# Stick-breaking attention: from log-space sums by matmul to a sigmoid times a running product by a VectorE scan

### What is the reference?

```python
def stick_breaking_attention(q, k, v):        # q, k, v: 4 heads x 1024 positions x 128
    for i in range(n_blocks):                 # 8 blocks of 128 queries
        n_keys = (i + 1) * 128
        z = q[block i] @ k[:n_keys].T * scale
        lf = where(mask, log_sigmoid(-z), 0.0)        # mask: key strictly before query
        rev = inclusive_sum_from_the_right(lf)        # over the keys of each query
        w = exp(where(mask, z + rev, -inf))
        out[block i] = w @ v[:n_keys]
```

### Which lines change?

The queries now lie on the partitions. There are 32 steps, one for each head and block of 128 queries, in each head from the longest row of keys (1024) to the shortest (128). The logits of a step fill up to two banks. ScalarE takes two sigmoids of them: `stay`, the sigmoid of -z, and `take`, that of z. VectorE forms the running product of `stay` from the right by `tensor_tensor_scan` (multiply, then a minimum with the same operand) and multiplies it by `take`. TensorE transposes the weights 128 columns at a time into PSUM, ScalarE copies them to SBUF, and the values are accumulated in 128x128 matmuls. The matmuls with the triangle and with the all-ones matrix, `lfsum`, and the Abs, Exp and Ln passes are gone; the table load written by hand ahead of the stage is gone too.

```diff
-SB_STEPS = []
-for _b in range(TT - 1, -1, -1):
-    for _h in (1, 0):
-        _q0 = max(_b * P, _h * 512)
-        if _q0 < (_h + 1) * 512:
-            SB_STEPS.append((_b, _q0, (_h + 1) * 512 - _q0, _q0 == _b * P))
+SB_STEPS = [(head, i) for head in range(SH) for i in range(TT - 1, -1, -1)]
 NSB = len(SB_STEPS)
+QG = 4
 LN_EXP_SET = 6
-ZB = 4
 
 
...
-                   [("lfsum", [P, 2, T], F32), ("wgt", [P, 2, 512], F32), ("on1", [P, 2, MW], F32)])
+                   [("sbw", [P, 2, T], F32), ("sbwT", [P, 2, T], F32)],
+                   [("pad_b", [P, 2, T], F32), ("on1", [P, 2, MW], F32)])
...
-                   [("pad_c", [P, SH, T], F32), ("lt", [P, 3, 512], F32), ("sp", [P, 3, 512], F32)])
+                   [("pad_c", [P, SH, T], F32), ("stay", [P, 2, T], F32), ("take", [P, 2, T], F32)])
...
+        def sb_group(n):
+
+            head, i = SB_STEPS[n]
+            return head, i // QG, 2 * head + 1 - i // QG
+
+        def sb_last(n):
+
+            return 0 <= n < NSB and SB_STEPS[n][1] % QG == 0
 
...
             link(pool.memset(negm[:], 0.0))
             link(pool.affine_select(out=negm[:], in_=negm[:], compare_op=ALU.is_gt, fill=-BIG, base=0,
-                                    pattern=[[1, P]], channel_multiplier=-1))
+                                    pattern=[[-1, P]], channel_multiplier=1))
...
-            def head_out(head):
-                act.wait_ge(sem("av_ready"), (head + 1) * NSB)
-                for h in range(2):
-                    act.activation(A["hth_a"][:, head, h * 512:(h + 1) * 512], bank(4 + 2 * (head % 2) + h), ACT.Copy
-                                   ).then_inc(sem("sbo_hi"), 1)
-
-            load_ln_exp()
-
-            for head in range(SH):
-                for i in range(NSB + 1):
-                    n = head * NSB + i
-                    if i < NSB:
-                        b, q0, w, diag = SB_STEPS[i]
-                        lt = C["lt"][:, n % 3, 0:w]
-                        act.wait_ge(sem("z_ready"), n + 1)
-                        if n >= 3:
-                            act.wait_ge(sem("sp_ready"), n - 2)
-                        link(act.activation(lt, PS[:, n % ZB, 0:w], ACT.Abs))
-                        link(act.activation(lt, lt, ACT.Exp, scale=-1.0))
-                        act.activation(lt, lt, ACT.Ln, bias=1.0).then_inc(sem("l_ready"), 1)
-                    if i >= 1:
-                        m = n - 1
-                        b, q0, w, diag = SB_STEPS[i - 1]
-                        act.wait_ge(sem("r_ready"), m + 1)
-                        if m >= 2:
-                            act.wait_ge(sem("av_ready"), m - 1)
-                        act.activation(B["wgt"][:, m % 2, 0:w], PS[:, m % ZB, 0:w], ACT.Exp).then_inc(sem("wgt_ready"), 1)
-                    if i == 3 and head:
-                        head_out(head - 1)
-            head_out(SH - 1)
+            def shares(n):
+                head, i = SB_STEPS[n]
+                w = (i + 1) * P
+                act.wait_ge(sem("z_ready"), n + 1)
+                if n >= 2:
+                    act.wait_ge(sem("left_ready"), n - 1)
+                act.activation(C["stay"][:, n % 2, 0:w], banks(2 * (n % 2))[:, 0:w], ACT.Sigmoid, scale=-1.0
+                               ).then_inc(sem("stay_ready"), 1)
+                if n >= 2:
+                    act.wait_ge(sem("sbw_ready"), n - 1)
+                act.activation(C["take"][:, n % 2, 0:w], banks(2 * (n % 2))[:, 0:w], ACT.Sigmoid
+                               ).then_inc(sem("take_ready"), 1)
+
+            def weights_out(n):
+                w = (SB_STEPS[n][1] + 1) * P
+                act.wait_ge(sem("wt_ready"), n + 1)
+                if n >= 2:
+                    act.wait_ge(sem("av_ready"), n - 1)
+                act.activation(B["sbwT"][:, n % 2, 0:w], banks(4)[:, 0:w], ACT.Copy).then_inc(sem("wt_out"), 1)
+
+            def group_out(n):
+                head, half, g = sb_group(n)
+                act.wait_ge(sem("av_ready"), n + 1)
+                act.activation(A["hth_a"][:, head, half * 512:(half + 1) * 512], bank(6 + g % 2), ACT.Copy
+                               ).then_inc(sem("sbo_hi"), 1)
+
+            for n in range(NSB + 5):
+                if n < NSB:
+                    shares(n)
+                if 2 <= n < NSB + 2:
+                    weights_out(n - 2)
+                if sb_last(n - 4):
+                    group_out(n - 4)
             for c in range(4):
                 advance(CH["wo", 1, c])
...
-            lfsum = B["lfsum"]
-
-            def head_lo(head):
-                for h in range(2):
-                    dve.wait_ge(sem("sbo_hi"), 2 * head + h + 1)
-                    q = slice(h * 512, (h + 1) * 512)
-                    dve.tensor_tensor(A["htl_a"][:, head, q], bank(4 + 2 * (head % 2) + h), A["hth_a"][:, head, q].bitcast(F32),
-                                      ALU.subtract).then_inc(sem("sbo_lo"), 1)
-
-            for head in range(SH):
-                for i, (b, q0, w, diag) in enumerate(SB_STEPS):
-                    n = head * NSB + i
-                    s = C["sp"][:, n % 3, 0:w]
-                    dve.wait_ge(sem("l_ready"), n + 1)
-                    if n >= 3:
-                        dve.wait_ge(sem("r_ready"), n - 2)
-                    dve.scalar_tensor_tensor(out=s, in0=PS[:, n % ZB, 0:w], scalar=0.0, in1=C["lt"][:, n % 3, 0:w],
-                                             op0=ALU.max, op1=ALU.add).then_inc(sem("sp_ready"), 1)
-                    dve.wait_ge(sem("sp_ready"), n + 1)
-                    if i == 3 and head:
-                        head_lo(head - 1)
-                    if b == 0:
-                        continue
-                    new, old = lfsum[:, b % 2, :], lfsum[:, (b + 1) % 2, :]
-
-                    last = [m for m in range(n) if SB_STEPS[m % NSB][0] % 2 != b % 2]
-                    if last:
-                        dve.wait_ge(sem("r_ready"), last[-1] + 1)
-                    d = P if diag else 0
-                    if diag:
-                        ins = dve.tensor_copy(new[:, q0:q0 + P], s[:, 0:P])
-                    if w > d:
-                        ins = dve.tensor_tensor(new[:, q0 + d:q0 + w], old[:, q0 + d:q0 + w], s[:, d:w], ALU.add)
-                    ins.then_inc(sem("sum_ready"), 1)
-                    dve.wait_ge(sem("sum_ready"), SUMS(n))
-            head_lo(SH - 1)
+            def group_low(n):
+                head, half, g = sb_group(n)
+                dve.wait_ge(sem("sbo_hi"), g + 1)
+                q = slice(half * 512, (half + 1) * 512)
+                dve.tensor_tensor(A["htl_a"][:, head, q], bank(6 + g % 2), A["hth_a"][:, head, q].bitcast(F32),
+                                  ALU.subtract).then_inc(sem("sbo_lo"), 1)
+
+            for n in range(NSB + 5):
+                if n < NSB:
+                    w = (SB_STEPS[n][1] + 1) * P
+                    stay, left = C["stay"][:, n % 2, :], hb[:, n % 2 * T:(n % 2 + 1) * T]
+                    dve.wait_ge(sem("stay_ready"), n + 1)
+                    dve.tensor_tensor_scan(out=left[:, 0:w - 1][:, ::-1], data0=stay[:, 1:w][:, ::-1], data1=stay[:, 1:w][:, ::-1],
+                                           initial=1.0, op0=ALU.mult, op1=ALU.min).then_inc(sem("left_ready"), 1)
+                    dve.wait_ge(sem("left_ready"), n + 1)
+                    dve.wait_ge(sem("take_ready"), n + 1)
+                    if n >= 2:
+                        dve.wait_ge(sem("wt_ready"), n - 1)
+                    dve.tensor_tensor(B["sbw"][:, n % 2, 0:w], C["take"][:, n % 2, 0:w], left[:, 0:w], ALU.mult
+                                      ).then_inc(sem("sbw_ready"), 1)
+                if sb_last(n - 4):
+                    group_low(n - 4)
...
             def logits(n):
-                head, i = divmod(n, NSB)
-                b, q0, w, diag = SB_STEPS[i]
-                if n >= ZB:
-                    pe.wait_ge(sem("wgt_ready"), n - ZB + 1)
-                ins = pe.matmul(PS[:, n % ZB, 0:w], kT[:, head, b * P:(b + 1) * P], qT[:, head, q0:q0 + w], start=True,
-                                stop=not diag, skip_group_check=True)
-                if diag:
-                    ins = pe.matmul(PS[:, n % ZB, 0:P], ident[:], negm[:], start=False, stop=True, skip_group_check=True)
-                ins.then_inc(sem("z_ready"), 1)
-
-            def remainders(n):
-
-                head, i = divmod(n, NSB)
-                b, q0, w, diag = SB_STEPS[i]
-                pe.wait_ge(sem("sp_ready"), n + 1)
-                d = P if diag else 0
-                ins = pe.matmul(PS[:, n % ZB, 0:w], nuinc[:], C["sp"][:, n % 3, 0:w], start=False, stop=w == d,
-                                skip_group_check=True)
-                if w > d:
-                    before = [m for m in range(head * NSB, n) if SB_STEPS[m % NSB][0] == b + 1 and
-                              SB_STEPS[m % NSB][1] // 512 == q0 // 512]
```

(68 more changed lines are left out.)

### Where does the old version spend its time?

The page is one execution under the profiler, slowest core; times in us unless marked ns, Lnnn a source line. Parts: engine busy times, 40 slices in busy tenths (PEclk is TensorE's granted clock), DMA queues, the critical chain, the costliest instruction groups (busy, mean ns, idle before and its releaser), DMA issues.

```text
span 1537.9 us, 20329 instructions
## 1 busy us (share of the span) xinstructions
PE 1277.1 (83%) x7753; PEld 1034.5 (67%) x7753; DVE 886.3 (58%) x1534; ACT 621.9 (40%) x1163; POOL 204.6 (13%) x148
## 2 busy tenths in 40 slices
PE   3798995998698749999249999879998986799990
PEld 3676774655598648888139999755555975688770
DVE  3659979987522457777572135333443234577775
ACT  4431121134602326666332323446764031466650
POOL 1000000000000015665000000000000000365530
PEclk9799998999899869999759999989999997799995
DMA  7311200000230339999651010000003231699978
GB/s 276 83 31 27 56 28 28 1 1 14 111 109 34 133 125 373 380 378 341 248 196 40 29 49 22 1 1 1 1 1 116 91 120 45 229 377 374 369 252 328
DMA packets 90617, 208.23 MB, mean 135 GB/s; under 512 B 24693, under 2 KB 56439, under 8 KB 80536
## 3 DMA queue, kind: packets, MB, share of 16 engines
q1 hardware_dynamic: 57312, 158.35, 28.3%
q0 software_dynamic: 17856, 33.59, 5.9%
q10 hardware_dynamic: 15352, 14.98, 2.8%
HBM read 189.04 MB, written 49.28 MB: 155 GB/s over the span
## 4 chain that ended last, share of the span: by engine, by line
PE 71%; DVE 9%; DMA 8%; ACT 6%; issue 5%; SPq 0%; ACTq 0%; POOL 0%; DVEq 0%; POOLq 0%
PE PS L1365 8%; PE PS L1366 8%; PE PS L1367 8%; PE PS L1517 6%; PE PS L1505 3%; PE PS L1506 3%; PE PS L1507 3%; PE PS L1576 3%; PE PS L1486 3%; DMA yg<-ybuf 3%; PE PS L1342 3%; PE PS L1598 2%; PE PS L1600 2%; PE PS L1599 2%; DMA ybuf<-ysb,idx 2%
## 5 line engine op out<-in xcount | busy, mean ns | idle before, releaser
L1365 PE MATMUL PS<-whi,hth_a 128*128 128x256 f32 x768 | 218.9, 285 | 18.2 <-DVE htl_a L1261 12.6
L509 POOL DMA_INDIRECT xg<-hn,idx x62 | 64.2, 1036 | 1232.8 <-DVE idx L1101 1108.2
L1366 PE MATMUL PS<-wlo,hth_a 128*128 128x256 f32 x768 | 217.4, 283 | 0.0
L1367 PE MATMUL PS<-whi,htl_a 128*128 128x256 f32 x768 | 216.8, 282 | 0.0
L560 ACT ACTIVATE whi<-wraw 128x2048 fp32r<-128x2048 f32 (+1 forms) x81 | 153.2, 1896 | 131.2 <-PE PS L1367 73.0
L910 DVE TENSOR_TENSOR wlo<-wraw,whi 128x2048 fp32r<-128x2048 f32 (+1 forms) x81 | 182.7, 2259 | 16.4 <-ACT whi L560 16.3
L1365 PEld LDWEIGHTS PS<-whi,hth_a 128*128 128x128 f32 x768 | 147.5, 192 | 20.4 <-DVE htl_a L1261 13.5
L1366 PEld LDWEIGHTS PS<-wlo,hth_a 128*128 128x128 f32 x768 | 147.6, 192 | 0.2 <-issue 0.2
L1367 PEld LDWEIGHTS PS<-whi,htl_a 128*128 128x128 f32 x768 | 147.3, 192 | 0.0
L1505 PE MATMUL PS<-whi,xth 128*128 128x256 f32 x496 | 145.6, 293 | 0.0
L516 POOL DMA_INDIRECT ybuf<-ysb,idx x62 | 134.4, 2167 | 63.6 <-DVE ysb L1123 46.3
(11 more groups left out here) (245 smaller groups left out, 2615.9 us busy)
## 6 DMA issues: line engine op xcount, KB each, us to landing
wraw<-in_moe_w_in SPq DMA_DIRECT2D x62, 1024.0 KB, 8.8
dn<-in_moe_w_down SPq DMA_DIRECT2D x32, 512.0 KB, 9.5
yg<-ybuf SPq DMA_DIRECT2D x16, 1024.0 KB, 11.7
hb<-in_moe_w_down SPq DMA_DIRECT2D x30, 512.0 KB, 10.4
X<-in_x SPq DMA_DIRECT2D x16, 512.0 KB, 10.3
hn<-hb ACTq DMA_DIRECT2D x16, 512.0 KB, 2.7
wraw<-in_w_in_a SPq DMA_DIRECT2D x12, 512.0 KB, 5.3
wraw<-in_w_mem_kv SPq DMA_DIRECT2D x4, 1024.0 KB, 8.7
```

The costliest lines, as they stand in the source:

```text
L1365: pe.matmul(o, hi(k)[:, tok], whi(n)[:, ws], start=k == 0, stop=False)
L1366: pe.matmul(o, hi(k)[:, tok], wlo(n)[:, ws], start=False, stop=False)
L1367: ins = pe.matmul(o, lo(k)[:, tok], whi(n)[:, ws], start=False, stop=k == nk - 1)
```

### What were the times without the change?

| | |
|---|---|
| median of three runs | 1543.94 us (1543.12 to 1546.3) |
| profiled execution | 1539.61 us, span 1537.9 us |
| mean granted TensorE clock | 0.909 |
| busy, share of the span | PE 83%, DVE 58%, ACT 40%, POOL 13% |
| chain that ended last | PE 71%, DVE 9%, DMA 8%, ACT 6%, issue 5% |
| stick-breaking stage | first logits at 1036.2 us, last split begins at 1177.93 us |

### What happened to the run time?

Run time went down by 3.5%.

The changed kernel takes 1491.39 us (median of four, 1486.34 to 1492.55) against 1545.12 us of the kernel before in the same comparison: a ratio of 0.9649 (95% interval 0.9632 to 0.9666), some 54 us faster. The prediction was 1503 us, with a range of 1490 to 1522; the gain was a third larger than the 41 us that its sum gave, and the measured time lies close to the lower end of the range.

The account below looks back on a forecast made before the run. The prediction took TensorE to bound the stage: about 85 us of its work, 10 of stalls and 7 of fill, table load and drain made 102 us, 41 less, so 1503 us, range 1490 to 1522.

Parts of the forecast that it names:

- the 41 us that its sum gave: Stick-breaking stage: forecast to come to 102 us, 41 less, giving a kernel of 1503 us.
- TensorE bounds the stage: Stage before the change: TensorE busy 34.73 of 36 us in a middle stretch, ScalarE 24.94, VectorE 13.80, no DMA moving.
- The price of TensorE's work, 124 us before and 85 us after: Stage matmuls at 0.86 us per 512 columns: 124 us, less 55 of sums, plus 16 of transposes, about 85.
- ScalarE at 70 us and VectorE at 55 to 80 us, both under TensorE: Changed stage: ScalarE's three passes 65 us, 70 with output copies; VectorE's multiply 25, scan 25 to 50, plus splits.
- Stalls of 2 to 3 us a head and 7 us of fill and drain, 17 us: Changed stage: 2 to 3 us of stall at each head's start, 10 in all; 7 for fill, table load and drain.
- The chain of the longest step: Each head's start: sigmoid, scan, multiply and transpose follow one another for some 5 us behind little matmul work.
- a scan so dear that VectorE bounds: Changed stage, rival: scan of six passes, 149 us, VectorE bounds at 180 us, kernel 1581 us; chance of slower 0.05.
- a milder form: Changed stage, VectorE: a scan of four passes would end near 1530 us; no chance of its own given.
- Exposed waits between the engines: Changed stage: waits between engines would shrink the gain; no size or chance of its own given.
- a clock that falls in a less busy stage: Changed stage: a falling clock would shrink the gain; no size or chance of its own given.

### Why was the prediction right, and where its size was off?

The main cause of the gain is TensorE's work. The stick-breaking stage is bound by fp32 matmuls, and the change takes out the ones that formed the sums over later keys, the triangle and the all-ones products, some 55 us, and puts in transposes of about 16 us. With as much matmul work as was removed put back as idle work into the changed kernel, its sigmoids and its scan untouched, the time returned to 1540.9 us beside 1542.0 us for the kernel before (ratio 0.9996, 0.9982 to 1.001), and the stage to 143.1 us from 93.2. The change as a whole took 54 us off (1491.4 against 1545.1 us). ScalarE's lighter work gave little by itself, but in the old form it was needed for TensorE's relief to count in full, as told below.

**TensorE bounds the stage: held.** In a 36 us stretch of the kernel before it was busy for 34.7 us, at the 2.4 GHz level. When two of ScalarE's four passes were left out of the kernel before, with all matmuls in place, only 8 us of the stage's 143 went (1534.7 us in total).

**The price of TensorE's work, 124 us before and 85 us after: held within some 3%.** Where the scan was replaced by a cheap pass and TensorE had next to no gap left (busy 23.98 of 24 us), a head, from the output copies of one to those of the next, took 21.91 us, 88 us for four, 3 us over the 85. The removed work had been priced at 55 us; with as much put back into the changed kernel a head took 35.29 us, which is 53.5 us for four heads more than those 21.91 us. The 124 us were not measured by themselves; an estimate from these two, 87.6 us less 16 of transposes plus 53.5, gives 125. Eight fp32 transposes took 0.9 us, 0.11 each, as predicted. Each is one record of 273 ns, but the next starts after 0.11 us. The Trainium skill, "TensorE: Matmul & The Clock Gate", part 4, gives about 275 ns for one 128x128 bf16 transpose within a kernel; the length of these fp32 records agrees, while the spacing of their starts in a row is what such a row of transposes costs here.

**ScalarE at 70 us and VectorE at 55 to 80 us, both under TensorE: held.** They were busy for 62 and 72 us of the stage's 93. The scan, for which no row existed, came out at the dear end of the estimate: 2290 ns for 1023 columns where the multiply of 1024 takes 1226 ns, some 43 us in all within the 25 to 50 estimated.

**Stalls of 2 to 3 us a head and 7 us of fill and drain, 17 us: this was the term that missed.** The stage was 93.2 us and not 102. A head took 22.40 us, 0.5 us more than with a cheap pass for the scan, so the stalls were about 0.5 us a head, 2 us in all and not 10. Four heads make 89.6 us, which leaves 3.6 us and not 7 for all of the fill and drain. Together that is 5.6 us instead of 17; the matmul work, 3 us dearer than summed, took a part of that back. The chain of the longest step was sized well: the mask matmul, sigmoid, scan and multiply of 1024 columns took 4.9 us between the end of its logits and its first transpose. What was wrong was to book it as a stall behind "little matmul work". TensorE ran two more sets of logits and the last small steps of the previous head in that time and idled for 0.2 us, then 0.44 us at the next step. So the stage shrank by 49.8 us instead of 41. The 54 us of the medians are a few microseconds more than that. They are within what the rest of the kernel varies: the stage's start alone lay anywhere from 1036.2 to 1042.5 us in the profiles, with the same work ahead of it, and in the later comparisons the kernel before took 1542.0 and 1542.9 us instead of 1545.1.

**What the sum did not say: without less ScalarE work, the relief of TensorE would not have given this gain in the old form.** With 45 us of matmul work taken out of the kernel before and its ScalarE work kept, only 29 us of the stage went (1509.6 us in total). ScalarE was then busy for 96 of 114 us, and TensorE waited for its last pass. Leaving out two ScalarE passes as well brought the stage to 91.9 us (1490.7 us in total): the two reliefs alone gave 29 and 8 us, and 51 together. The prediction reached the right side because it laid the new ScalarE sum, three passes, beside TensorE's. In the changed kernel, one of the two sigmoids computed twice, so that there are four passes again, costs 6 us of the stage (99.2 us). Its four passes are lighter than the old four, ScalarE busy for 81 us against 96 us, in part because a step has up to 1024 columns in one pass; that difference is as large as the one between the two stages, 99.2 and 113.8 us. Whether what holds the old form up is ScalarE's amount of work or the length of the way through its passes, and what the order of the engines' programs adds, was not tried.

**The rivals: did not come.** The first was a scan so dear that VectorE bounds. It needed the cost of six passes (of four in a milder form), and the scan took two. Nearly half of the scan's time taken away gave 2.9 us of the stage and nothing that the total time can show with certainty. Exposed waits between the engines came to 2 us in all, as said. Another was a clock that falls in a less busy stage: the granted clock was 1.00 in the stage before and after.

### What carries over to other kernels?

Where an engine bounds a stage, price the change on that engine by the distance from one start to the next, and then lay the new sums of all engines side by side: relief of one is worth only what the next one leaves, here 29 of 45 us until ScalarE was relieved too. The scan cost about two passes of VectorE here, and a scan that takes running sums off a busy TensorE is cheap as long as VectorE stays below it. Before a long hand-over is booked as a stall, count what the bounding engine has queued in front of it; in this pipeline, two or three steps deep, nearly 5 us of latency cost it about half a microsecond a head. And a pass over 1024 columns was cheaper than two over 512 (1.02 against 1.20 us on ScalarE), so a layout with longer rows relieves that engine as well.

### What did the runs show of the hardware that was not expected?

A share of the chain of waits was no price: the scan held 19% of a head in that view, and taking away nearly half of its time shortened the stage by 3%. The fp32 transposes and the 128-column value matmuls, each with its own weight load, kept pace with their columns. The pieces of the chain of waits for one step of the changed kernel (start, us, what):

```profile
1074.44 1.79 PE PS L1663 x16
1076.22 0.86 PE PS L1641 x2
```

Sixteen value passes of 128 columns took 1.79 us, 0.112 each, beside 0.43 us for each pass of 512 columns of logits, so cutting 512-column products into 128-column ones cost about 4% here.
